# Input turned once for two projection passes, attention loads spread, and three score banks with two transpose banks

## The diff under test

Projection: in the first pass the split, turned tile (high and low part) is stored to a new DRAM tensor; in the second pass norm, transposes and split are left out, and the tile is loaded from there. Attention: the first key and query loads are cut into the first 128 columns and the rest, further key and value loads, the constants and the causal bias are issued from within the prompt's steps, and the prompt's scores go round three banks while the ring of transposes has two. MLP: the first column block and the first mix load come in halves. Some semaphores are merged so that their number holds.

```diff
             return isinstance(n, int) and n == 0
...
+        def more(h, it):
+            return h == 0 and not (isinstance(it, int) and it == NT)
...
+                def turned_x(it, half):
...
+                    return io["xT"][bass.ds(it, 1), half].rearrange("o p (c n) -> (o p) c n", n=P)
...
                 def load_w(k, pieces=range(PIECES)):
...
                     r = rows_of(it)
-                    if not (isinstance(it, int) and h and it >= NT - 1):
+                    if h == 0 and not (isinstance(it, int) and it >= NT - 1):
                         sp.wait_ge(xs_ready, n + 1)
                         load(after(after(it)), b)
+                    if h == 0:
+                        sp.wait_ge(xT_ready, n * 2 + 2)
+                        for half, src in enumerate((xT_hi, xT_lo)):
+                            sp.dma_start(turned_x(it, half)[:, :, 0:r],
+                                         src[b][:, :, 0:r].bitcast(F32)).then_inc(xT_stored[b], 16)
+                    if not more(h, it) and not last(n):
+                        to = after(it)
+                        rows = rows_of(to)
+                        sp.wait_ge(z_summed, n * NG + 1)
+                        if h == 0:
+                            sp.wait_ge(xT_stored[0], 32 * (NT // 2 + 1))
+                            sp.wait_ge(xT_stored[1], 32 * (NT // 2))
+                        for half, dst in enumerate((xT_hi, xT_lo)):
+                            sp.dma_start(dst[1 - b][:, :, 0:rows].bitcast(F32),
+                                         turned_x(to, half)[:, :, 0:rows]).then_inc(x_landed[1 - b], 16)
                     if isinstance(it, int) and h == 0 and it >= NT - 2:
...
                         dve.wait_ge(z_summed, (n - 1) * NG + 1)
+                        dve.wait_ge(xT_stored[b], (n - b) * 16)
                     for h in halves:
...
                     r = rows_of(it)
-                    if not first(n):
+                    if h:
+                        pe.wait_ge(x_landed[b], n * 16 - 7 * 16)
+                    elif not first(n):
                         pe.wait_ge(xT_ready, n * 2 + 2)
...
                         m.then_inc(z_summed, 1)
-                        if i == 1 and not last(n):
+                        if i == 1 and more(h, it):
                             turn(after(it), n + 1, 1 - b)
...
     NG = NP * NT // OT
-    TURNS, WB, OB, QB, KB, VB, CB = 3, 4, 2, 2, 6, 5, 5
+    TURNS, SB, WB, OB, QB, KB, VB, CB = 2, 3, 4, 2, 2, 6, 5, 5
     HK, HV = 3, 3
...
+        FILL_AT = {4: 2, 12: 3, 18: 4}
+        KEYS_AT, CLASS_AT = {4: [2], 12: [3], 18: [4], 24: [5]}, {4: [2], 12: [3], 18: [4]}
+        for p in range(NP):
+            for i in range(4):
+                KEYS_AT.setdefault(32 * p + 31 + i * (4 if p + 1 < NP else 1), []).append(4 * p + i + KB)
+                CLASS_AT.setdefault(32 * (p + 1) + 1 + 3 * i, []).append(4 * p + i + CB)
         consts = (("bias_new", bias_new), ("own_slot", own_slot), ("bias_win", bias_win), ("own_head", own_head),
...
-                def load_q(n):
+                def load_q(n, at=0, end=512, landed=None):
...
-                    pair, cols = n // 4, slice(n % 4 * 512, (n % 4 + 1) * 512)
+                    pair, cols = n // 4, slice(n % 4 * 512 + at, n % 4 * 512 + end)
+                    landed = landed or q_in[n % QB]
...
-                    sp.dma_start(q_pair[n % QB][:].bitcast(F32), whole).then_inc(q_in[n % QB], 16)
+                    sp.dma_start(q_pair[n % QB][:, :, at:end].bitcast(F32), whole).then_inc(landed, 16)
...
-                        sp.dma_start(q_swap[n % QB][f::2].bitcast(F32), half).then_inc(q_in[n % QB], 16)
...
-                def load_k(n):
+                        sp.dma_start(q_swap[n % QB][f::2, :, at:end].bitcast(F32), half).then_inc(landed, 16)
...
+                def load_k(n, at=0, end=512, landed=None):
...
-                    pair, cols = n // 4, slice(n % 4 * 512, (n % 4 + 1) * 512)
+                    pair, cols = n // 4, slice(n % 4 * 512 + at, n % 4 * 512 + end)
...
-                    sp.dma_start(k_pair[:, :, n % KB, :].bitcast(F32), whole).then_inc(k_in[n % KB], 16)
+                    sp.dma_start(k_pair[:, :, n % KB, at:end].bitcast(F32), whole).then_inc(landed or k_in[n % KB], 16)
...
                                         load_q(block_of(x) + QB)
-                                if not is_diff(x) and x % 32 == 31:
-                                    sp.wait_ge(s_full, 2 * part0[x + 1])
-                                    for i in range(4):
-                                        load_k(x // 32 * 4 + i + KB)
-                                elif is_diff(x) and tile_of(x) == NT - 1 and block_of(x) - 3 + j + KB < 2 * NP * 4:
+                                if is_diff(x) and tile_of(x) == NT - 1 and block_of(x) - 3 + j + KB < 2 * NP * 4:
                                     sp.wait_ge(s_full, 2 * (part0[x] + j + 1))
...
                                 near_across(u)
+                                for n in KEYS_AT.get(u, ()):
+                                    if n >= KB:
+                                        sp.wait_ge(s_full, 2 * part0[((n - KB) // 4 + 1) * 32])
+                                    load_k(n)
+                                for n in CLASS_AT.get(u, ()):
+                                    if n >= CB:
+                                        sp.wait_ge(wT_used, part0[((n - CB) // 4 + 1) * 32])
+                                    load_class_v(n)
+                                if u in FILL_AT:
+                                    load_v(FILL_AT[u])
+                                if u == 5:
+                                    for name, dst in consts:
+                                        sp.dma_start(dst[:], io[name]).then_inc(const_in, 16)
+                                if u == 30:
+                                    sp.dma_start(bias_causal[:], io["bias_causal"][:, S // 2:S]).then_inc(far_bias_in, 16)
                             if u >= 0 and j < n_parts(u) and part0[u] + j:
...
                                         load_v(n - 1 + VB)
-                                    if x2 % 32 == 31:
-                                        sp.wait_ge(wT_used, part0[x2] + 1)
-                                        for i in range(4):
-                                            load_class_v(n - 3 + i + CB)
                                     if x2 == DIFF0 - 1:
...
                 sp.dma_start(table[:], io["page_table"]).then_inc(table_in, 16)
-                load_k(0)
-                load_q(0)
-                sp.dma_start(bias_near[:], io["bias_near"]).then_inc(bias_in, 16)
+                load_k(0, 0, P, first_in)
+                load_q(0, 0, P, first_in)
+                sp.dma_start(bias_near[:], io["bias_near"]).then_inc(near_bias_in, 16)
+                load_k(0, P)
+                load_q(0, P)
                 load_v(0)
-                sp.dma_start(bias_class[:], io["bias_class"]).then_inc(bias_in, 16)
+                sp.dma_start(bias_class[:], io["bias_class"]).then_inc(far_bias_in, 16)
                 load_class_v(0)
...
                 load_keys(0)
+                load_keys(1)
                 load_k(1)
                 load_q(1)
-                load_keys(1)
                 load_v(1)
...
                 load_keys(2)
-                for n in range(2, KB):
-                    load_k(n)
-                    if n < VB:
-                        load_v(n)
-                        load_class_v(n)
-                for name, dst in consts:
-                    sp.dma_start(dst[:], io[name]).then_inc(const_in, 16)
-                sp.dma_start(bias_causal[:], io["bias_causal"][:, S // 2:S]).then_inc(causal_in, 16)
                 together(prompt(), decode())
...
                     a = qc % QB
-                    if is_diff(u) or u % 8 == 0:
+                    if u == 0:
+                        pe.wait_ge(first_in, 16 * 4)
+                    elif is_diff(u) or u % 8 == 0 or u == 1:
                         pe.wait_ge(k_in[kc % KB], 16 * (kc // KB + 1))
-                    if j == 0:
+                    if j == 0 and u:
                         pe.wait_ge(q_in[a], 48 * (qc // QB + 1))
...
                     for mp in range(2):
-                        wait(pe, s_used, 2 * n - 1 + mp if n else 0)
+                        wait(pe, s_used, 2 * n + mp + 1 - SB)
                         for slot, pick, at, cols in pieces:
...
                                     keys = k_pair[:, mp, slot, pick]
-                                ins = nc.tensor.matmul(s_ps[mp][:, at:at + cols], rows, keys, start=(i == 0), stop=(i == 1))
+                                ins = nc.tensor.matmul(s_ps[(2 * n + mp) % SB][:, at:at + cols], rows, keys, start=(i == 0), stop=(i == 1))
                         ins.then_inc(s_full, 1)
...
-                load_mix(0, 0)
-                load_cols(0)
```

(90 more changed lines are left out.)

## What the kernel has to compute

```python
def layer(h):
    qa, ka, va, qb, kb, vb = project_qkv(rmsnorm(h, norm_attn), w_in, pos)
    oa = combine_branches([dilated_branch(qa, ka, va, w, d)
                           for w, d in ((128, 1), (512, 4), (2048, 16))])
    ob = diff_head_norm((softmax(q1 @ k1) - lam * softmax(q2 @ k2)) @ vb)
    h = h + concat(oa, ob) @ w_out
    u = rmsnorm(h, norm_mlp) @ w_up
    return h + square(relu(u)) @ w_down
y = rmsnorm(layer(x), final_norm)
```

## Where the time went without the edit

| what | before |
|---|---|
| time, median of 3 (lowest to highest) | 3768.45 us (3766.31 to 3772.95) |
| the profiled execution's own time, and its span | 3774.35 us, 3772.7 us |
| TensorE busy | 3587.0 us, 95% of the span |
| VectorE, ScalarE busy | 2279.4 us, 1569.2 us |
| DMA moved | 737.78 MB, mean 196 GB/s |

### Its profile

How to read it: one execution, slowest core, us unless ns; L and a number is a source line. 1 busy time by engine, 2 the same in 40 slices (tenths; PEclk the granted TensorE clock), 3 DMA queues, 4 the chain that set the end, 5 groups by cost and what they waited for, 6 DMA issues and landing times. The chain is left out here.

```text
span 3772.7 us, 67669 instructions
## 1 busy us (share of the span) xinstructions
PE 3587.0 (95%) x23410; PEld 3134.1 (83%) x23410; DVE 2279.4 (60%) x4867; ACT 1569.2 (42%) x3030; POOL 354.7 (9%) x668
## 2 busy tenths in 40 slices
PE   8999998799999999999898999999999999999998
PEld 7887886577676777676676999999999999999998
DVE  5445443355465666666665667676766767676665
ACT  3223221454455445454454444344344434444433
POOL 0000000122222122222221000000000000000000
PEclk9999999799999999999998999999999999999999
DMA  5334333898888879797875655465455536553653
GB/s 172 116 115 155 111 111 112 263 305 256 284 272 285 282 236 319 239 309 254 284 236 159 208 166 166 122 210 166 146 179 183 166 117 211 171 170 118 195 159 93
DMA packets 537531, 737.78 MB, mean 196 GB/s; under 512 B 46920, under 2 KB 356424, under 8 KB 535945
## 3 DMA queue, kind: packets, MB, share of 16 engines
q1 hardware_dynamic: 487881, 517.45, 44.2%
q0 software_dynamic: 48768, 216.05, 17.0%
q10 hardware_dynamic: 576, 0.35, 0.0%
HBM read 665.94 MB, written 134.61 MB: 212 GB/s over the span
## 5 line engine op out<-in xcount | busy, mean ns | idle before, releaser
L2227 DVE TENSOR_TENSOR d_y<-d_y,d_dps 128x416 f32<-128x416 f32 x640 | 370.3, 585 | 232.1 <-PE d_dps L1857 232.1
L1855 PE MATMUL d_dps<-d_u_hi,d_down_hi 128*128 128x416 f32 x1280 | 457.6, 357 | 11.1 <-DVE d_y L2227 11.1
L1857 PE MATMUL d_ups<-d_h_hi,d_up_lo 128*128 128x416 f32 x1280 | 451.9, 353 | 0.0
L1857 PE MATMUL d_dps<-d_u_hi,d_down_lo 128*128 128x416 f32 x1280 | 451.6, 353 | 0.0
L1855 PE MATMUL d_ups<-d_h_hi,d_up_hi 128*128 128x416 f32 x1280 | 450.0, 352 | 0.0
L1856 PE MATMUL d_dps<-d_u_lo,d_down_hi 128*128 128x416 f32 x1280 | 446.9, 349 | 0.0
L1856 PE MATMUL d_ups<-d_h_lo,d_up_hi 128*128 128x416 f32 x1280 | 446.7, 349 | 0.0
L770 POOL DMA_DIRECT2D c_v<-in_v_cache x512 | 275.7, 539 | 948.9 <-issue 948.9
L1117 PE MATMUL turn<-ident,c_k 128*128 128x128 f32 x2304 | 322.0, 282 | 38.5 <-DMA c_k<-in_k_cache 20.0
L417 PE MATMUL a_zps<-a_w_hi,a_xT_hi 128*128 128x512 f32 (+1 forms) x816 | 327.5, 401 | 1.4 <-DVE a_xT_lo L314 1.3
L419 PE MATMUL a_zps<-a_w_hi,a_xT_lo 128*128 128x512 f32 (+1 forms) x816 | 325.6, 399 | 0.0
(11 more groups left out here) (218 smaller groups left out, 6776.6 us busy)
## 6 DMA issues: line engine op xcount, KB each, us to landing
c_k<-in_k_cache SPq DMA_DIRECT2D x512, 256.0 KB, 3.8
c_v<-in_v_cache POOLq DMA_DIRECT2D x512, 256.0 KB, 4.4
d_up_raw<-in_w_up SPq DMA_DIRECT2D x160, 512.0 KB, 4.3
d_down_raw<-in_w_down SPq DMA_DIRECT2D x80, 1024.0 KB, 5.4
out_ka_win<-in_ka_state POOLq DMA_DIRECT2D x32, 832.0 KB, 5.4
out_va_win<-in_va_state POOLq DMA_DIRECT2D x32, 832.0 KB, 5.2
d_up_raw<-in_w_out SPq DMA_DIRECT2D x40, 512.0 KB, 4.2
a_x<-in_x_prompt SPq DMA_DIRECT2D x32, 512.0 KB, 4.2
```

The lines of the kernel that those rows point to most:

```text
L1855: nc.tensor.matmul(dst, w_hi, x_hi, start=first, stop=False)
L1857: return nc.tensor.matmul(dst, w_lo, x_hi, start=False, stop=last)
L2227: nc.vector.tensor_tensor(part, part, d_ps[k % DB][:, 0:W], ALU.add).then_inc(d_used, 1)
```

## On the chip

Run time went up by 1.4%.

The changed kernel takes 3824.47 us (median of 4 runs, 3817.05 to 3829.55) against 3770.70 us before on the same chip: a ratio of 1.0142, with a 95% interval from 1.0119 to 1.0165. It is slower by about 54 us. The profiled execution has a span of 3826.7 us, 54.0 us over that of before.

What follows compares the result with a forecast made beforehand. The prediction took TensorE to set the pace almost throughout. Its terms, -13 - 24 - 4 - 10 + 35 = -16 us, gave 3752 us, with a range of 3710 to 3815 us.

Steps and rivals of the forecast that it cites:

- The projection, about 13 us from dropping the second pass's transposes: Projection, second pass: dropping transposes for sixteen full tiles and a small one saves about 13 us; store and reload stay hidden.
- Some 24 us back at the start of attention: Start of attention: of 37 us TensorE waits for cache scores and first query block, some 24 us come back.
- 4 us from halved first columns in the MLP: Before the MLP's first product: halving the 12.3 us series of load, cast and rest may give 4 us.
- 10 us from a third score bank: Attention scores: a third bank returns 10 us of the 12.6 us and 6 us that scores wait for VectorE.
- 35 us for two transpose banks: Cached-key turns: one in five of 576 pays some 0.3 us more because a pair awaits its copies, 35 us lost.
- the way to the other side: Cached-key turns: copies also stand behind ScalarE's exponentials; half pay 0.35 us, banks cost 100 us, 3817 us; chance of slower 0.36.
- The sum without the banks: Projection, start of attention and MLP start together: the terms -13, -24 and -4 us.
- The banks were put at +25 us: Attention's score and transpose banks together: -10 us for the third score bank, +35 us for two transpose banks.

## Afterwards

### Why the prediction was wrong

The main cause of the outcome is the ring of transposes with two banks instead of three. With the banks alone changed the kernel took 3855.55 us instead of 3768.63 us, 87 us more; with everything but the banks changed it took 3725.82 us, 43 us less. The two together made 3824.47 us, 54 us more than before. On top of the rest the banks cost some 97 us (54 and 43, each against the kernel before as timed beside it); the intervals don't separate that from the 87 us alone.

Point by point, as the prediction put it:

- **The projection, about 13 us from dropping the second pass's transposes.** Right, 2 us short. Its last transposes start 15.1 us earlier, and the store and reload of the turned tiles were hidden: TensorE was busy for all of 300 to 500 us and for 129.4 of the next 130 us. (645 us over 34 steps are 19.0 us a tile, not 18.7; nothing hangs on it.)
- **Some 24 us back at the start of attention.** Right in kind and nearly in size. The longest wait in front of the cache scores fell from 25.8 to 9.4 us, while the waits for the first query block, 10.9 us before, came to 11.9 us in two. With the whole change but three transpose banks kept, the first transposes of the coefficients, which stand behind these waits, came 34.2 us earlier, 19.1 us of it beyond the projection's share. The moved loads gave some more later: the dilated heads were 7.0 us and the differential heads 4.8 us shorter than before.
- **4 us from halved first columns in the MLP.** Wrong in sign. The first product does come sooner after the issue of attention's last store, 9.1 us instead of 11.5 us. But the second column block, which the stage needs next, is cast 19.7 us after that store instead of 16.0 us, and TensorE then waits 4.3 us for it. From that store to the product that spreads the first inverse roots, which stands behind the second column block, all five kernels with the old start took 21.5 to 21.9 us, the two with the new start 24.9 and 26.0 us: 3 to 4.5 us lost. That the extra transfers in front of the block delay it is likely from the order of issue, but wasn't tried alone.
- **10 us from a third score bank.** Wrong. The waits of scores for VectorE did fall by that much, from 18.3 to 8.5 us, but at two transpose banks the kernel took 3857.41 us without the third bank and 3855.55 us with it. The turns of the prompt's weights waited 9.7 us more for VectorE in return. VectorE's work behind the scores was the limit there, not the bank, so the wait moved. Beside three transpose banks a third score bank was not tried, as all eight banks were then in use.
- **35 us for two transpose banks: one in five of 576 cached-key turns at 0.3 us.** This is the step that failed. (A turn is one filling of a bank by four transposes.) In the changed kernel 122 of 576 cached-key turns wait for a copy, close to one in five. But only 67 of these waits are of the kind that the prediction had in mind, a pair that can't be refilled before its copies are out; they take 0.35 us each, near the 0.3 us forecast. In one such stretch a pair of banks took 1.30 to 1.37 us instead of 0.88 us: a copy began some 0.2 us after its bank was full, took 0.59 us on ScalarE, and TensorE began again 0.06 to 0.14 us after its end.

  Three things were left out of the sum. First, copies that stand behind other work of their engine: 55 waits, 0.72 us each and up to 2.8 us. The prediction named them only as the way to the other side, and only for ScalarE; 26 of them, 22.7 us, stand behind VectorE. With both kinds the 122 waits take 63.1 us, 0.52 us each, where the kernel before has 22 and 13.2 us. Second, the other users of the ring: with three banks, but an added wait that lets only probabilities, prompt weights, coefficients and inverses go as if there were two, the kernel before lost 31 us; with that wait at the cached keys alone it lost 75 us, of which an estimated 14 us may be the added wait itself (158 times 0.09 us). Third, the restart: a transpose lasts 0.28 us but the next one starts 0.11 us after it, so each stop adds some 0.16 us that a profile counts as busy (eight transposes take 1.04 us before a stop, at a pitch of 0.88 us).

  The account closes between the profiled executions of the kernel before and of the one with the banks alone changed, 77.1 us apart: 68.6 us more of waits for copies (170 instead of 36), 22.4 us more of busy TensorE, and 14.4 us less of waits for the loads of cached keys.

The sum without the banks was -41 us, and -43 us were measured. That is so near in part by luck: the start of attention gave 5 us less than forecast and the MLP lost time instead of winning 4 us, and some 17 us that nobody had forecast came back later in attention (7.0 and 4.8 us in the two groups of heads, 5.1 us between them). The banks were put at +25 us, and cost 87 to 97 us. The way to the other side that the prediction named, half of the cached-key turns at 0.35 us, 100 us and 3817 us, came within 8 us of the result; it named the right cause beside the round trip, copies behind other work. The size was luck: 288 cached-key turns at 0.35 us stood there, and the trace shows 122 at 0.52 us, with the other users of the ring and the restarts making up the rest.

The short ring shows in the profile as the same small gap over and over on the busiest engine; in 67 of the 122 waits the copying engine had been idle in front of its copy too. Here is one stretch of the differential heads, kernel before (us, then busy time and instructions of TensorE, its weight loads, VectorE, ScalarE and GpSimd; granted clock, DMA share, GB/s):

```profile
1400.00:1600.00 200.00, 184.69 (x1616) 142.39 (x1615) 131.67 (x376) 101.12 (x202) 43.84 (x81) 0.99 0.81 267
```

And the kernel after:

```profile
1400.00:1600.00 200.00, 176.44 (x1470) 130.87 (x1463) 124.57 (x357) 95.06 (x191) 42.75 (x79) 0.98 0.77 254
```

In the same 200 us TensorE gets through 1470 matmuls instead of 1616, 9% fewer, at nearly the same granted clock. Every engine and the DMA queues do less, so none of them has run out of time; what is missing is a free bank while a copy is under way or stands behind other work. The Trainium skill, in "Perfetto Trace Analysis", section "Optimization Strategy", reads the same gap repeating on the engine that should be saturated as a possible lack of SBUF or PSUM buffers for the next tile; this trace agrees, with 8.3 us less of busy TensorE in these 200 us, and differential heads that take 798.4 us with two transpose banks and 737.7 us with three in the changed kernel. The same page, section "Matmuls", asks that independent groups rotate through PSUM banks so that copying one out overlaps the next; here the rotation was still there with two banks, but too short, by the 1.30 us a pair instead of 0.88 us.

### What to carry to other kernels

The least number of banks in a ring follows from the round trip, not from the copy alone: fill, start of the copy, copy, and the way back (here 0.44 + 0.2 + 0.59 + 0.14 us, 1.37 us, about three fills). Take that length from one run of turns in the timeline and divide it by the fill before a bank is taken away, and count every user of the ring. A copy that stands behind other work of its engine comes on top: here that was 39.6 of the 63.1 us at the cached keys, so a bank also pays for the longest work that the copying engines do between copies. A wait that a new buffer removes is a gain only if the engine that was waited for isn't asked again one step on: 9.8 us of score waits came back as 9.7 us of waits for weights.

### What the runs showed of the hardware that was not expected

TensorE's added idle time did not cost clock. Between 1400 and 1600 us it was busy 8.3 us less, in gaps that were mostly under a microsecond, and the granted clock read 0.98 instead of 0.99, so nearly all of the stretch ran at the upper level; the mean over the span was 0.985 after and 0.980 before. In all timed runs it was 0.985 to 0.987 for the changed kernel, with two transpose banks or three, and 0.979 to 0.984 for the kernel before, so a little of what the change gives outside the banks may be clock; no run separates that. The lowest readings stayed where they were, at the start of attention, behind the long waits (0.70 before and 0.73 after between 630 and 700 us).
